# Moving the pooled features' projection ahead of the values' projection, and leaving only the retention's gate between the attention units

## The edit

The projections become `PARTS = [3, 0, 1, 5, 2]`. Part 5 is new: the 256 columns of pooled features as a projection of its own, made transposed in four tiles of 512 rows, ahead of the values. ACT copies its four tiles into `pu` at once. POOL makes the windowed sums after it has split the values' weights and before it splits the gate's. The sums are now built with two buffers `wa`, `wb` of exactly 1024 columns (short copies instead of zeroed margins), and the last difference is written into `pu`.

The fill makes only the gate, in quarter pieces: each of iterations 3 to 18 does 12 matmuls of 256 columns. A gate bank is finished at every fourth iteration and copied plainly; after the last one ACT runs one Silu over all of `gr` (128x2048). The factors of the retention's norm are no longer multiplied by POOL: they come in as one column per 128 features (`rgc`) and are applied when the turned blocks are read, one instruction for each 128 columns, on ACT and on DVE.

The small inputs have places of their own and are loaded ahead of part 1's weights, `sp_borrow` is gone, and the pairs of slots that the probabilities borrow are counted from where the loads stand (`apart_slots`). The insertions move: `WINDOWS` from iterations 26, 27, 30, 31 to 19 to 22, `RET_TURNS` from 21 to 25, 28, 29, 32 to 23 to 30.

```diff
     def sp_mix(self, sp, l):
         for i, n in enumerate(self.PARTS):
-            c0 = (0, 512, 1024, 1536)[n]
-            while n == 1 and self.wn % NS != 3:
-                self.wn += 1
+            c0, w = {0: (0, 512), 1: (512, 512), 2: (1024, 512), 3: (1536, 512), 5: (2304, 256)}[n]
             for k in range(8):
-                self.load(sp, ("c", l, n, k), [(0, win[blk(k), c0:c0 + 512])])
+                self.load(sp, ("c", l, n, k), [(0, win[blk(k), c0:c0 + w])])
             if i == 1:
...
+                sp.dma_start(self.inv[:], self.I["k_inv"]).then_inc(*S.up("ld_mix", l, 16))
...
+                sp.wait_ge(*S.at("pw_zero", l))
+                for g in range(4):
+                    r = slice(64 * (g % 2), 64 * (g % 2) + 64)
+                    sp.dma_start(self.pw[r, g // 2, r], self.I["pool_w_2"][l, g]).then_inc(*S.up("ld_pw", l, 16))
...
         for k in range(8):
-            self.load(sp, ("c", l, 4, k), [(0, win[blk(k), 2048:2560])])
-        self.sp_borrow(sp, l)
+            self.load(sp, ("c", l, 4, k), [(0, win[blk(k), 2048:2304])])
...
-        n, second = divmod(i - self.FILL_FROM, 2)
-        if not self.FILL_FROM <= i < self.FILL_END:
-            return None
-        return (n, second, range(8) if n < 4 else range(4 * second, 4 * second + 4))
+        s = i - self.FILL_FROM
+        return (s // 4, s // 2 % 2, range(4 * (s % 2), 4 * (s % 2) + 4)) if 0 <= s < self.FILL_END - self.FILL_FROM else None
...
     def pool_mix(self, q, l):
-        for n in [*self.PARTS[1:], 4]:
+        for n in self.PARTS[1:]:
             for k in range(8):
                 self.split(q, ("c", l, n, k))
+        self.pool_windows(q, l)
+        for k in range(8):
+            self.split(q, ("c", l, 4, k))
         self.pool_ret_scale(q, l)
-        self.pool_windows(q, l)
...
     def act_fill(self, q, l, n):
         q.wait_ge(*S.at("tile", key))
-        if n < 4:
-            ins = q.activation(self.gr[:, 2 * n:2 * n + 2, :], src.rearrange("p (a b) -> p a b", a=2), ACT.Silu)
-        else:
-            m, hf = divmod(n - 4, 2)
-            ins = q.activation(self.pu[:, m, 16 + 512 * hf:528 + 512 * hf], src, ACT.Copy)
-        ins.then_inc(*B.free(key, "evac_a"))
+        q.wait_ge(*S.at("p_seq", ("windows", l, 1)))
+        q.activation(self.gr[:, 2 * n:2 * n + 2, :], ps[:, B.of(key), :].rearrange("p (a b) -> p a b", a=2), ACT.Copy).then_inc(
+            *B.free(key, "evac_a"))
+        if n == 3:
+            q.wait_ge(*B.done(key))
+            q.activation(self.gr[:], self.gr[:], ACT.Silu).then_inc(*S.up("ret_gate", l))
...
-    RET_TURNS = {21: 0, 22: 1, 23: 2, 24: 3, 25: 4, 28: 5, 29: 6, 32: 7}
-    WINDOWS = {26: (0, 0), 27: (0, 1), 30: (1, 0), 31: (1, 1)}
+    RET_TURNS = {23: 0, 24: 1, 25: 2, 26: 3, 27: 4, 28: 5, 29: 6, 30: 7}
+    WINDOWS = {19: (0, 0), 20: (0, 1), 21: (1, 0), 22: (1, 1)}
...
     def act_diff(self, q, l):
             if i in self.RET_TURNS:
-                self.act_hi(q, ("T", "ret", l, self.RET_TURNS[i]), 4, 2, self.RET_TURNS[i])
+                for m in range(2):
+                    ins = q.activation(self.thi[:, 4 + m, blk(j)], ps[:, B.of(key), blk(m)], ACT.Copy, scale=self.rgc[:, m:m + 1])
...
     def dve_diff(self, q, l):
-            if i == self.FILL_END:
-                q.wait_ge(*S.at("tile", ("fill", l, 7)))
-                q.memset(self.pw[:], 0.0).then_inc(*S.up("pw_zero", l))
-                for x in (*self.wa, self.wb):
-                    ins = q.memset(x[:, 0:16], 0.0)
...
             if i in self.RET_TURNS:
-                self.dve_lo(q, ("T", "ret", l, self.RET_TURNS[i]), 4, 2, self.RET_TURNS[i])
+                for m in range(2):
+                    ins = q.stt(self.tlo[:, 4 + m, blk(j)], ps[:, B.of(key), blk(m)], self.rgc[:, m:m + 1],
+                                self.thi[:, 4 + m, blk(j)].bitcast(F32), ALU.mult, ALU.subtract)
...
     def pool_ret_scale(self, q, l):
+        q.wait_ge(*S.at("ret_gate", l))
         for j in range(8):
             q.wait_ge(*S.at("ret_unit", (l, j)))
-            q.wait_ge(*self.B.done(("fill", l, j // 2)))
-            q.tensor_tensor(self.on[j], self.on[j], self.gr[:, j, :], ALU.mult).then_inc(*S.up("ret_gated", (l, j)))
-        q.wait_ge(*S.at("ld_mix", l))
-        for j in range(8):
-            q.wait_ge(*S.at("ret_gated", (l, j)))
-            q.tensor_tensor(self.on[j], self.on[j], self.rg[:], ALU.mult).then_inc(*S.up("ret_scaled", (l, j)))
+            q.tensor_tensor(self.on[j], self.on[j], self.gr[:, j, :], ALU.mult).then_inc(*S.up("ret_scaled", (l, j)))
```

More of the change, by code:

```diff
@@ L432, in layout @@
         self.qb = [self.tfi[:, 8, half(i)] for i in range(2)]
-        self.wa, self.wb = [s2.new(f"wa{m}", [128, 1040]) for m in range(2)], s2.new("wb", [128, 1040])
         def blocks(x):
             return x.rearrange("p (a b) -> p a b", b=128)
[L438 to L443, removed]
+        self.p1 = [blocks(self.place("r_p0", [128, 1024], F32, spare)[:]), blocks(self.tfi[:, 8, :]), None, blocks(self.tfl[:, 8, :])]
         self.co = self.cq[:].rearrange("p a (j e) -> p j a e", e=128)
@@ new lines, in sp_mix, with apart_slots, p1_of @@
+        self.wn += 3
+        pair, one = self.apart_slots(l)
+        for s in (pair, pair + 1):
+            self.freeing[s] = [lambda: S.at("turned", ("cT", l, 31, 0))]
+        self.freeing[one] = [lambda: S.at("pv", ("c", l, 30))]
+    def apart_slots(self, l):
+        a, b, c = self.apart[l]
+        return (a, c) if b == a + 1 else (b, a)
+    def p1_of(self, l, u):
+        pair = self.apart_slots(l)[0]
+        return self.p1[u % 4] if u % 4 != 2 else self.wfh[:, pair:pair + 2, :].rearrange("p a (b c) -> p (a b) c", c=128)
@@ L2176, in turn_of @@
             return ("q", 4 * b + k) if k < 4 else None
[L2177 removed]
+        return ("k", k) if n == 5 and b == 0 else None
     def rope_at(self, n, b, k):
[L2181 removed]
+        m, c = (n, 0) if b else ({0: 3, 1: 0, 5: 1}.get(n), 1)
         return (m, 4 * c + k) if m in (3, 0, 1) and k < 4 else None
@@ L2229, in pe_fill @@
         key = ("fill", l, n)
-        if not second:
+        if not second and steps[0] == 0:
             B.take(key, "f1")
@@ L2233, in pe_fill @@
                 q.wait_ge(*event)
-        bank = B.of(key)
+        r = blk(2 * n + second)
+        out = self.ps[:, B.of(key), 256 * second:256 * second + 256]
         for k in steps:
@@ L2301, in act_mix @@
         for n in self.PARTS:
-            for b in range(2):
+            for b in range(1 if n == 5 else 2):
                 for k in range(8):
@@ L2315, in act_mix @@
                         self.act_exp(q, l, i)
+                for m, hf in items_T(2, 4) if n == 5 else ():
+                    key = (("c", l, 5), (m, hf))
+                    q.wait_ge(*S.at("tile", key))
+                    q.activation(self.pu[:, m, 16 + hf * 512:16 + hf * 512 + 512], ps[:, B.of(key), :], ACT.Copy).then_inc(
+                        *B.free(key, "evac_a"))
                 for j in range(4 * b, 4 * b + 4):
@@ L2552, in act_diff @@
                     q.wait_ge(*S.at("pv", ("c", l, u - 2)))
-                q.activation(self.aT[u % 2][0][:, 0:w, :], ps[:, B.of(key), 0:128 * w].rearrange("p (a b) -> p a b", b=128), ACT.Copy).then_inc(*B.free(key, "evac_a"))
+                q.activation(self.aT_of(l, u, 0)[:, 0:w, :], ps[:, B.of(key), 0:128 * w].rearrange("p (a b) -> p a b", b=128), ACT.Copy).then_inc(*B.free(key, "evac_a"))
             if 4 <= i < 36:
```

142 lines of the change are left out of this document (66 added, 76 removed).

## What the kernel has to compute

```python
h = rms_norm(x, norm_mix_pre[l])
q_da, k_da, v_da, q_r, k_r, v_r, g_r, u_pool = split(h @ w_in[l])   # 512,512,512,128,128,256,256,256 columns
# attention of differences: 4 heads, two maps each of width 64, causal, 1024 rows
s = einsum('bhmqd,bhmkd->bhmqk', rotary(q), rotary(k)) * 64 ** -0.5
p = softmax(where(causal, s, -inf)); a = p[:, :, 0] - lam * p[:, :, 1]
o_da = rms_norm(a @ v, subln_g) * (1 - lam_init)
# retention: 4 heads, chunks of 128 rows, a state carried from chunk to chunk, o of shape (B, S, 4, 64)
o = (o - mean(o)) * rsqrt(var(o) + EPS) * ret_g.reshape(4, 64)
o_ret = silu(g_r) * o
# pooling: 4 groups of 64 columns, running means over windows of 2, 4, 8, 16 rows
pooled = running_mean(u_pool, w) - u_pool
o_pool = einsum('bsgp,gpq->bsgq', pooled, pool_w) * pool_scale
mix = concatenate([o_da, o_ret, o_pool], -1) @ w_out[l]             # then a norm, the residual and an MLP
```

## Baseline

| | us |
|---|---|
| median of three runs | 4022.1 |
| the profiled execution | 4017.8 |
| its span, first to last instruction | 4015.8 |
| PE busy, share of the span | 3837.7, 96% |
| DVE busy | 2232.7, 56% |
| POOL busy | 1906.1, 47% |
| ACT busy | 1454.2, 36% |

### Profiler output for the unedited kernel

How to read it: one execution, slowest core, us unless ns; L and a number is a source line. 1 busy time by engine, 2 the same in 40 slices (tenths; PEclk the granted TensorE clock), 3 DMA queues, 4 the chain that set the end, 5 groups by cost and what they waited for, 6 DMA issues and landing times.

```text
span 4015.8 us, 49833 instructions
## 1 busy us (share of the span) xinstructions
PE 3837.7 (96%) x19191; PEld 3114.5 (78%) x19191; DVE 2232.7 (56%) x3490; ACT 1454.2 (36%) x2934; POOL 1906.1 (47%) x1675
## 2 busy tenths in 40 slices
PE   8999999999999999899898999999999898999998
PEld 4677778777888887788677788888778576888887
DVE  2242336482777775653637777724644638777533
ACT  1132223132666663325534333312225534333211
POOL 1313123282333333522424788887332426788975
PEclk9999999999999999999899999999999899999999
DMA  5312211232000002210023222453210022222543
GB/s 180 116 52 78 71 49 57 78 112 66 5 8 9 9 9 69 95 40 22 24 77 97 84 80 84 141 182 113 95 43 22 28 95 93 82 79 83 178 160 125
DMA packets 245204, 310.37 MB, mean 77 GB/s; under 512 B 38548, under 2 KB 156708, under 8 KB 244968
## 3 DMA queue, kind: packets, MB, share of 16 engines
q1 hardware_dynamic: 212152, 231.87, 18.6%
q10 hardware_dynamic: 32816, 75.32, 5.5%
HBM read 253.48 MB, written 51.53 MB: 76 GB/s over the span
## 4 chain that ended last, share of the span: by engine, by line
PE 74%; DVE 16%; ACT 4%; issue 3%; POOL 1%; DMA 1%; ACTq 0%; SPq 0%; DVEq 0%; POOLq 0%
PE ps L130 70%; PE ps L133 4%; DVE ml_p L142 3%; DVE cst_sm L153 3%; ACT thi L136 2%; DVE da_sg L159 1%; DVE tlo L142 1%; DVE f_ta L150 1%; DVE f_tb L150 1%; ACT ml_o L136 1%; ACT tfi L136 0%; DVE cst_sm L150 0%; POOL mlo_z L142 0%; POOL mix_z L142 0%; ACT m_junk L136 0%
## 5 line engine op out<-in xcount | busy, mean ns | idle before, releaser
L139 POOL CAST whi<-wst 128x512 fp32r<-128x512 f32 (+2 forms) x508 | 420.1, 827 | 1343.5 <-DMA wst<-in_a_w_in 454.0
L142 POOL TENSOR_TENSOR wlo<-wst,whi 128x512 fp32r<-128x512 f32 (+2 forms) x634 | 930.6, 1475 | 40.8
L130 PE MATMUL ps<-whi,thi 128*128 128x512 f32 (+3 forms) x1816 | 710.6, 391 | 17.6 <-ACT c_rn L136 5.2
L130 PE MATMUL ps<-whi,tlo 128*128 128x512 f32 (+3 forms) x1816 | 686.4, 378 | 0.0
L130 PE MATMUL ps<-wlo,thi 128*128 128x512 f32 (+3 forms) x1816 | 685.9, 378 | 0.0
L130 PEld LDWEIGHTS ps<-whi,thi 128*128 128x128 f32 x1816 | 345.2, 190 | 99.5 <-issue 26.0
L130 PEld LDWEIGHTS ps<-wlo,thi 128*128 128x128 f32 x1816 | 345.4, 190 | 57.7 <-issue 3.8
L130 PEld LDWEIGHTS ps<-whi,tlo 128*128 128x128 f32 x1816 | 344.7, 190 | 58.1
L130 PE MATMUL ps<-thi,whi 128*128 128x512 f32 x856 | 340.8, 398 | 15.9 <-POOL wlo L142 12.3
L130 PE MATMUL ps<-thi,wlo 128*128 128x512 f32 x856 | 337.6, 394 | 0.0
L130 PE MATMUL ps<-tlo,whi 128*128 128x512 f32 x856 | 337.5, 394 | 0.0
(11 more groups left out here) (392 smaller groups left out, 8203.8 us busy)
## 6 DMA issues: line engine op xcount, KB each, us to landing
wst<-in_w_down SPq DMA_DIRECT2D x140, 256.0 KB, 3.2
wst<-in_w_up SPq DMA_DIRECT2D x126, 256.0 KB, 2.9
scr_h<-f_tb SPq DMA_DIRECT2D x44, 512.0 KB, 4.0
wst<-in_w_in SPq DMA_DIRECT2D x80, 256.0 KB, 2.7
wst<-in_a_w_in SPq DMA_DIRECT2D x72, 192.0 KB, 2.4
wst<-in_ada_w SPq DMA_DIRECT2D x48, 256.0 KB, 3.2
da_am<-in_ada_w SPq DMA_DIRECT2D x48, 256.0 KB, 2.6
f_T2lw<-scr_h SPq DMA_DIRECT2D x48, 256.0 KB, 3.6
```

Of the source, the lines that this page charges most:

```text
L130: return self.none if self.e is None else self.e.matmul(*a, **k)
L139: return self.none if self.e is None else self.e.tensor_copy(*a)
L142: return self.none if self.e is None else self.e.tensor_tensor(*a)
```

## A guess before measuring

PE bounds projections and fill; from iteration 19 the loop through PE, ACT and DVE does. Terms sum to +2.0 us a layer, +4 for two, on the 4022.1 us median: 4026 us, range 4010 to 4038 for 8 in 10.

## Timing with the edit

Change in run time: +0.36%.

| | us |
|---|---|
| before, median of six runs | 4020.5 (4016.5 to 4024.6) |
| changed, median of six runs | 4034.0 (4031.0 to 4040.3) |
| ratio | 1.0036, 95% interval 1.0023 to 1.0049 |
| changed, profiled execution and its span | 4039.4, 4037.6 |

The change makes the kernel slower by 13.5 us. The forecast was 4026 us: the time lies in the range of 4010 to 4038, but above what I expected, and past the 0.2% that I had most often placed it within. The two profiled executions are 21.8 us apart; about 8 of these lie ahead of the first mixer, in code that is alike in both, so that part is a difference between executions and not between kernels.

The account below looks back on a forecast made before the run.

Parts of the forecast that it names:

- a fill above 73 us: Iterations 3 to 18: forecast at about 70 us; taking above 73 would show the forecast wrong.
- Projections, +21.9 us: Projections: 96 pooled-feature matmuls at 0.228 us add 21.9 us a layer, and the fill loses the same.
- the zeroing: Iteration 19: its zeroing goes, -0.3 us a layer.
- Stalls of the fill, +1.5 us per layer: Iterations 8, 9, 10, 16, 17: with less fill PE waits for the second exponential, 0.3 us each; bounds 0 and 9.5.
- rival 2: Iterations 3 to 18: half a fill does not cover the loop, 8 us a layer more; 4042 us, chance 0.13.
- Windowed sums, -7.7 us: Second half: POOL's sums leave, so DVE's waits for POOL mostly go, -7.7 us a layer; bounds -9.5 and -3.
- Silu, +3.9 us: Iteration 19: copy, two table loads and one Silu on ACT delay unit 19's exponentials by 3.9 us; bounds 2.0 and 5.1.
- Turned blocks, +4.0 us: Turned blocks: second ACT and DVE instructions add 0.5 us at each of 8, 4.0 a layer; bounds 0 and 5.8.
- Clock, +0.6 us: Units 24 to 26: low clock can be the next limit with DVE freed, +0.6 us a layer; bounds -1 and +4.
- rival 3: Units 19 to 26: the low clock governs after PE idles, +4 us a layer on the forecast; 4033 us, chance 0.15.
- Rival 4: POOL's sums are late, gate weights come late, PE stalls at iteration 3, +5 us a layer; 4036 us, chance 0.05.
- Rival 1: Late stage: all 8.7 to 9.5 us of collision waiting come back, -5.5 us a layer; 4011 us, chance 0.22.

Follow-up runs that it names:

- v4_order: Changed kernel with VectorE's subtractions of the windowed and turned blocks moved to the end of their iterations: 4011.2 us, ratio 0.9982.
- v1_order: Kernel before, with layer 1's seven passed-over slots moved ahead of part 3 and VectorE's block subtractions at the end of their iterations: 3993.6 us, ratio 0.9937.

## Afterwards

### Why the prediction fell short

The time lies in the range, but in part by luck: without the 4.9 us that layer 1 won back, which no term had, it would have been about 4039 us, above the range. And the forecast had named a sign of being wrong that came: a fill above 73 us. It took 75.3.

- **Projections, +21.9 us.** Right for the matmuls: 21.8 in layer 0. The 1.1 us at the start of layer 0's mixer had no term; the zeroing had been counted as a gain of 0.3, at the place that it left. In layer 1 the projections grew by 16.9 only. This gain had no term either: I took the second layer as a repetition of the first, and the rows of the mixer that I worked from stood all in layer 0. There the chain of waits of the kernel before leaves PE for 16 us, from 2931.89 to 2948.37.
- **Stalls of the fill, +1.5 us per layer. This is the step that failed:** the term measured 5.7. The mechanism was the forecast's and the places were those named and iteration 18 besides, but I let PE "do about 0.44 of the first map's scores" in the meantime, and that work is worth next to nothing (0.03 us by the rows, 0.1 by the unit), since it would have run beside the second map's matmuls. The earlier trace rows could not show it, since there both maps start together. The stalls came to about 1 us in six units, where I had 0.3 in five. The mean iteration took 4.7 us, beyond the 4.4 us at which rival 2 was to decide: by its own condition rival 2 is what happened, at half its price (4.2 of 8 us a layer).
- **Windowed sums, -7.7 us.** The run that put them back measured 2.6 and 5.0, about the lower bound of 3. By this the term was twice too large; but that run moved the insertions back too, so the sums by themselves were not measured. I added up excesses of single VectorE instructions as if each reached the end. That a part is hidden, because VectorE waits for ScalarE there anyway, is likely and not shown.
- **Silu, +3.9 us.** The instruction rows were right (5.05 against 5.13), and its loads alone measured 1.9 of their 2.56. The whole term was not isolated. Iteration 19 grew by 6.0 us, more than the term: the first windowed block now stood there too, and VectorE waited 5.00 for it. With that block's subtraction behind the mixing (v4_order) the iteration takes 7.4 instead of 9.9. That the windowed blocks moved to iterations 19 to 22 I had taken as nothing, by counting insertions, 12 before and 12 after.
- **Turned blocks, +4.0 us.** 2.2 measured. The mechanism (VectorE waits for ScalarE ahead of the mixing) was right, and much larger than the term made of it: I priced the second instruction and not the wait in front of the first, since it was in both kernels. Taking that wait away was worth some 20 us to either kernel, the clock's part included.
- **Clock, +0.6 us.** The granted clock of the late stretch rose from 0.87 to 0.91; rival 3 did not happen. Rival 4 neither: PE is busy for 90.36 of 90.36 us ahead of the fill, and the sums end at 1862.49. Rival 1 needed all of the collisions back, and by the run with the sums 3.8 us came.

In the late stretch the misses work against each other (by these runs the sums gave back 3.9 less than forecast, the turned blocks cost 1.8 less), so that its +2.0 came near +0.5 says little for the terms. For both layers: the forecast's 4, plus 8.4 from the fill, plus 3.0 from the late stretch, plus 1.1 at the start of layer 0, less 4.9 from layer 1, is 11.6 us, where the account has 11.4.

The Trainium skill's page "SBUF — State Buffer", section "Who interferes with whom", says that a VectorE instruction with two SBUF inputs contends with a GpSimd instruction that reads SBUF. The rows agree: the mixing of 512 columns took 2.35 us beside GpSimd in v1_order (1956.54), and 0.75 beside an idle GpSimd in v4_order (2009.45). How much of that reaches the end is another matter: v1_order keeps these collisions (VectorE is busy 55.62 us in its late stretch, 53.87 before) and is the fastest kernel.

### What to carry to other kernels

Before pricing instructions that are added at a place, ask what stands behind them on their in-order engine and is ready: an eviction that waits for another engine belongs behind the work that does not wait, and here its place was worth 8 to 12 us per layer, of which 2 or more can be the clock's. Where a filler is cut, take the time from the second of two releases, and count work started on the first only if it would not have run beside the other. Read the second pass of a loop as closely as the first; its buffers may stand elsewhere in their ring.

### What the runs showed of the hardware

- Two fp32 matmuls of 64 rows each, one on either half of the partitions, run side by side: a block of eight of 512 columns took 1.77 to 1.99 us, and starting the first map's 1.05 us early saved 0.03 us (0.1 by the unit).
- Busy time of PE can be time that gains nothing: 37.61 of 37.65 us are busy, and in about 3 of them the first map's matmuls run alone, as from 1914.27 to 1915.39, while the second map's wait for their banks. The weight loads' row shows it.
- A table load and the instruction behind it were 0.02 us apart in the long Silu too (1964.19 + 1.28, then 1965.49), but taking both loads away gave back 1.9 us of their 2.56.
